# A two-layer recurrent decoder step: mLSTM outputs and head norm token by token, another order of chunks and sample states, RWKV products on VectorE, the end of S5 in three parts

### Which function is being tuned?

```python
def step(carry, xs):                 # mlstm_chunked, one chunk
    b = jnp.cumsum(fc, -1)
    dlog = jnp.where(causal, b[..., :, None] - b[..., None, :] + ic[..., None, :], -jnp.inf)
    inter = b + m[..., None]
    m_t = jnp.maximum(inter, jnp.max(dlog, -1))
    w = jnp.exp(dlog - m_t[..., None])
    s_inter = jnp.exp(inter - m_t)
    qk = jnp.einsum('bhtd,bhsd->bhts', qc, kc) * w
    num = s_inter[..., None] * jnp.einsum('bhvd,bhtd->bhtv', C, qc) + jnp.einsum('bhts,bhsv->bhtv', qk, vc)
    den = s_inter * jnp.einsum('bhd,bhtd->bht', n, qc) + jnp.sum(qk, -1)
    h = num / jnp.maximum(jnp.abs(den), jnp.exp(-m_t))[..., None]
    wl = jnp.exp(b[..., -1:] - b + ic - m_new[..., None])
    dec = jnp.exp(b[..., -1] + m - m_new)
    C_new = dec[..., None, None] * C + jnp.einsum('bhs,bhsv,bhsd->bhvd', wl, vc, kc)
...
hm = head_layer_norm(hm, ln_m_g, None, EPS)     # mean and variance over a head's 128 channels
y_m = o_gate * hm
...
w_log = -softplus(-(w0 + tanh(zs_w) @ w_up)) - 0.5     # RWKV
decay = jnp.exp(-jnp.exp(w_log))
a = jax.nn.sigmoid(a0 + zs_a @ a_up)
kk = kk * lax.rsqrt(jnp.maximum(jnp.sum(kk * kk, -1, keepdims=True), 1e-24))
kr = kr * (1.0 + (a - 1.0) * k_a)
...
ys = jax.nn.gelu(ys)                                   # S5
y_s = ys * jax.nn.sigmoid(jnp.matmul(ys, w_glu))
```

### Which lines change?

The mLSTM's outputs are made with tokens on partitions: per chunk and head one matmul of weights and values into `nd(h, 0)`, one of queries and state into `nd(h, 1)`, one of the state's update into `nd(h, 2)`. ScalarE scales the second by the read scale (`ml_num`), which is now a column per token, VectorE adds the first and updates the state head by head. The denominators, their reciprocal, the mean, the variance and the norm are done per chunk along the row (`norms`, `variances`, `ml_square`, `ml_scale`), and the result is turned back by transposes (`back`) and multiplied by the output gate. The columns that this needs (decays, write, read and floor rows) are made by 19 small matmuls inside the `e_in` projection (`mlstm_columns`, between its tiles). The scores of the next chunk stand behind a chunk's outputs. The broadcasts, the scaled queries and the ones-matmuls of the norm "mn" go; ScalarE multiplies the gain `ln_m_g` into the output gate during the projection.

The eight sample states lie where `x` lay (`xT`); their load waits no more for the projection's end, and `x` is read again by four loads behind the write of those states. The masked keys lie in `hT`. `s5_outputs` no longer waits for the sample states. The three RWKV products of GpSimd are VectorE's; the scale of the log decay goes into ScalarE's exponentials, and the two copies to `PL` go to ScalarE. At the end of S5 one weight tile is loaded before the third quarter, the other with the state's output behind the loop; the gate's matmuls run for quarters 0 and 1, then 2, then 3, and the fourth PSUM copy moves between the gelus.

```diff
...
+Cs = xT[:, :, :].rearrange("p a b -> p (a b)")[:, 0:4128].rearrange("p (h j n) -> p h j n", h=4, j=8)
+hflat = hT[:, :, :].rearrange("p a b -> p (a b)")
+qm = hT[:, 0:4, :]
...
-Km = dring[0:64, 0:2048].rearrange("p (h j n) -> p h j n", h=4, j=4)
-KM_PAIR = (3, 0, 1)
+Km = hflat[0:64, 4 * T:4 * T + 2048].rearrange("p (h j n) -> p h j n", h=4, j=4)
+KM_PAIR = (2, 3, 1)
...
-        if i == SP4 - 1:
-            sp.wait_ge(S("s5_x"), SP4)
-            preload("o_in")
-            out("s5", SO)
+        if i == 2:
+            sp.wait_ge(S("s5_x"), 2)
+            preload("o_in", (0,))
...
+    sp.wait_ge(S("s5_x"), SP4)
+    preload("o_in", (1,))
+    out("s5", SO)
...
-    pool.wait_ge(S("ml_sst"), 8)
...
-    pe.wait_ge(S("s5_gelu"), 3)
     pe.wait_ge(S("s5_yc"), SP4)
-    for k0, k1 in ((0, 3), (3, 4)):
-        if k0:
-            pe.wait_ge(S("s5_gelu"), 4)
+    for k0, k1 in ((0, 2), (2, 3), (3, 4)):
+        pe.wait_ge(S("s5_gelu"), k1)
         for m in (2, 3, 0, 1):
             for a in range(2):
                 for k in range(k0, k1):
                     last = mm(PP[m][:, a, 0:TH], wglu[:, k, m * P:(m + 1) * P],
                               Yf_tok[:, k, a * TH:(a + 1) * TH], k == 0, k == 3)
...
-    s5_y_copy(3)
     for k in range(4):
+        if k == 2:
+            s5_y_copy(3)
...
+    s5_mix(1)
...
-    sp.wait_ge(S("proj_done"), E_TILES)
     sp.dma_start(Csf, d["C"]).then_inc(S("C_in"), 16)
...
+    sp.wait_ge(S("sC_written"), 16)
+    for k in range(4):
+        sp.dma_start(xT[:, 2 * k:2 * k + 2, :], d["x"][:, 2 * k:2 * k + 2, :]).then_inc(X_IN[k], 16)
...
-    for p in range(RP):
-        a, cum, em = (prep[:, k, p % 2, :] for k in (1, 2, 4))
-        pool.wait_ge(S("rw_exp"), p + 1)
-        pool.wait_ge(S("rw_k"), p + 1)
-        tt(G, BK[:, p, 0, :], BK[:, p, 0, :], em, ALU.mult)
-        tt(G, BK[:, p, 1, :], a, em, ALU.mult)
-        tt(G, AR[:, p, 1, :], zr[:, p, :], cum, ALU.mult).then_inc(S("rw_pool"), 1)
...
+    def mlstm_columns():
         pe.wait_ge(S("consts_in"), 16)
+        pe.wait_ge(S("ml_exps"), 9)
         for h in range(MH):
             mm(bank(4)[:, 12 * h:12 * h + 12], sel[:, h, :], r_dec[:, 0:12])
+        for k, r in enumerate((r_w, r_s, r_e)):
+            for c in range(NCH + 1):
+                n = L if c < NCH else NSAMP
+                e = 48 + 20 * k + 4 * c
+                last = mm(bank(4)[0:n, e:e + 4], r[:, L * c:L * c + n], ident[0:4, 0:4])
...
+        def outputs(c):
...
+            if c == NCH:
+                pe.wait_ge(S("C_in"), 16)
             for h in range(MH):
+                if c:
+                    pe.wait_ge(S("ml_state"), 4 * (c - 1) + h + 1)
+                last = mm(nd(h, 0, n), att2[0:n, c % 2, h, 0:n], vaug[0:n, h, :])
                 if c < NCH:
+                    mm(nd(h, 1), zm[:, h, cols], Cst[:, h, :])
+                    last = mm(nd(h, 2), ktok[:, h, :], vaug[:, h, :])
                 else:
                     for j in range(8):
+                        last = mm(nd(h, 1, n), qm[:, h, 64 * j:64 * j + 64], Cs[:, h, j, :], j == 0, j == 7)
+                last.then_inc(S("ml_nd"), 1)
...
+        def back(c):
+            n = span(c)[0]
+            pe.wait_ge(S("hn_std"), HN["mn"] + c + 1)
+            b = bank(c % NCH)
+            for h in range(MH):
+                last = nc.tensor.transpose(b[:, h * n:(h + 1) * n], xc(c)[:, h, :], ident[0:n, 0:n])
+            last.then_inc(S("ml_back"), 1)
+        for s in range(2):
+            pe.wait_ge(FREE[s], USE["e_out"] // 2 + 1)
+        scores(0)
+        tokens(0)
+        for c in range(NCH + 1):
+            outputs(c)
             if c < NCH:
...
+                scores(c + 1)
+                tokens(c + 1)
+        pe.wait_ge(S("e_samples"), 1)
+        pe.wait_ge(S("ml_outc"), 1)
+        for c in range(NCH):
+            back(c)
+        for g in range(8):
+            if g == 2:
+                pe.wait_ge(S("ycat"), NCH)
+            if g >= 3:
+                pe.wait_ge(S("ml_sst"), g - 2)
+            h, j0 = g // 2, 2 * (g % 2)
+            for j in range(2):
+                for a in range(2):
+                    q = slice(32 * a, 32 * a + 32)
+                    last = mm(PP[KM_PAIR[g % 3]][:, a, 129 * j:129 * j + 129], Km[q, h, j0 + j, :],
+                              vaug[q, h, :])
+            last.then_inc(S("ml_supd"), 1)
+            if g == 2:
+                back(NCH)
...
-    project("e_in")
+    project("e_in", None, 11, mlstm_columns)
...
+    def ml_num(c):
+        n = L if c < NCH else NSAMP
+        if c >= 2:
+            act.wait_ge(S("hn_xc"), c - 1)
+        for h in range(MH):
+            act.wait_ge(S("ml_nd"), 4 * c + h + 1)
+            A(num2[0:n, c % 2, h, :], nd(h, 1, n), ACT.Identity, scale=rsc[0:n, c, h:h + 1]).then_inc(
+                S("ml_na"), 1)
...
+    def ml_square(c):
+        n = L if c < NCH else NSAMP
+        act.wait_ge(S("hn_xc"), c + 1)
+        if c:
+            act.wait_ge(S("hn_var"), c)
+        A(sqw[0:n], xc(c), ACT.Square).then_inc(S("hn_sq"), 1)
+    def ml_scale(c0, c1):
+        n = L if c0 < NCH else NSAMP
+        act.wait_ge(S("hn_var"), c1)
+        chain(A(mrst[0:n, c0:c1, :], mvar[0:n, c0:c1, :], ACT.Ln, scale=1.0 / MHD, bias=EPS))
+        chain(A(mrst[0:n, c0:c1, :], mrst[0:n, c0:c1, :], ACT.Exp, scale=-0.5))
+        for c in range(c0, c1):
+            for h in range(MH):
+                last = A(xc(c)[:, h, :], xc(c)[:, h, :], ACT.Identity, scale=mrst[0:n, c, h:h + 1])
+            last.then_inc(S("hn_std"), 1)
+    ml_exp(0)
+    ml_vtok(0)
+    for c in range(NCH + 1):
+        ml_num(c)
+        if c < NCH:
+            ml_exp(c + 1)
+            ml_vtok(c + 1)
+        ml_square(c)
+        if c == NCH - 1:
+            ml_scale(0, NCH)
+    ml_scale(NCH, NCH + 1)
...
-        A(prep[:, 4, p % 2, :], prep[:, 2, p % 2, :], ACT.Exp, scale=-1.0)
-        A(prep[:, 2, p % 2, :], prep[:, 2, p % 2, :], ACT.Exp)
-        A(prep[:, 3, p % 2, :], prep[:, 3, p % 2, :], ACT.Exp).then_inc(S("rw_exp"), 1)
+        A(prep[:, 4, p % 2, :], prep[:, 2, p % 2, :], ACT.Exp, scale=LOG_DECAY)
+        cum = prep[:, 2, p % 2, :]
+        chain(A(cum, cum, ACT.Exp, scale=-LOG_DECAY))
+        A(PL[:, p, 0:8], cum[:, 0:SEQ].rearrange("p (c n) -> p c n", n=LR)[:, :, LR - 1], ACT.Copy)
+        A(PL[:, p, 8:16], cum[:, SEQ:T].rearrange("p (c n) -> p c n", n=8)[:, :, 7], ACT.Copy)
+        A(prep[:, 3, p % 2, :], prep[:, 3, p % 2, :], ACT.Exp, scale=-LOG_DECAY).then_inc(S("rw_exp"), 1)
...
+        def keys(c):
+            dve.wait_ge(S("ml_tok"), c + 1)
             if c < NCH:
+                kp = bank(3).rearrange("p (h n) -> p h n", h=4)
+                tt(V, ktok, kp, bc(wlc[:, c, :], 2, 128), ALU.mult).then_inc(S("ml_tokc"), 1)
+                return
+            dst = qm.rearrange("p h (j x) -> p h j x", x=72)[:, :, :, 0:8]
+            V.tensor_copy(dst, zm[:, 0:4, SEQ:T].rearrange("p h (j n) -> p h j n", j=8)).then_inc(
+                S("ml_tokc"), 1)
+            kp = bank(3)[0:NSAMP].rearrange("p (h n) -> p h n", h=4)
+            chain(tt(V, wlm[0:64, :, 0:4], bc(wlc[0:64, c, :], 2, 4), bc(seqhalf, 1, 4), ALU.mult))
+            for h in range(MH):
+                last = tt(V, Km[:, h], bc(kp[:, h, :], 1, 4), bc(wlm[0:64, h, 0:4], 2, 128), ALU.mult)
+            last.then_inc(S("e_samples"), 1)
+        def outputs(c):
+            n = L if c < NCH else NSAMP
+            for h in range(MH):
+                dve.wait_ge(S("ml_na"), 4 * c + h + 1)
+                x = num2[0:n, c % 2, h, :]
+                ins = tt(V, x, x, nd(h, 0, n), ALU.add)
+                if c < NCH:
+                    ins = stt(Cst[:, h, :], Cst[:, h, :], decb[:, h, c:c + 1], nd(h, 2), ALU.mult, ALU.add)
+                    ins.then_inc(S("ml_state"), 1)
+                elif h == MH - 1:
+                    ins.then_inc(S("ml_outc"), 1)
+        def norms(c):
+            n = L if c < NCH else NSAMP
+            x = num2[0:n, c % 2, :, 0:128]
+            if c < NCH:
+                dve.wait_ge(S("ml_state"), 4 * c + 4)
             else:
...
+                dve.wait_ge(S("ml_outc"), 1)
+            den = num2[0:n, c % 2, :, 128]
+            chain(stt(mden[0:n], den, -1.0, den, ALU.mult, ALU.max))
+            chain(tt(V, mden[0:n], mden[0:n], emc[0:n, c, :], ALU.max))
+            chain(V.reciprocal(mden[0:n], mden[0:n]))
+            chain(tt(V, x, x, bc(mden[0:n], 2, 128), ALU.mult))
+            chain(V.tensor_reduce(msum[0:n, c, :], x, AX.X, ALU.add))
+            stt(xc(c), bc(msum[0:n, c, :], 2, 128), -1.0 / MHD, x, ALU.mult, ALU.add).then_inc(S("hn_xc"), 1)
+        def variances(c):
+            n = L if c < NCH else NSAMP
+            dve.wait_ge(S("hn_sq"), c + 1)
+            V.tensor_reduce(mvar[0:n, c, :], sqw[0:n], AX.X, ALU.add).then_inc(S("hn_var"), 1)
+        def back(c):
+            n, cols = (L, slice(L * c, L * c + L)) if c < NCH else (NSAMP, slice(SEQ, T))
```

(41 more changed lines are left out.)

258 lines of the change are left out of this document (91 added, 167 removed).

### What did one profiled run look like?

One profiled execution on the slowest core, in us unless ns is written; L12 is line 12 of the kernel. 1 busy time (PEld: TensorE's weight loads), 2 busy tenths in 40 slices (PEclk: granted clock), 3 DMA queues, 4 the chain that ended last, 5 costly groups with the idle time before them and its releaser, 6 DMA issues. The chain is left out here.

```text
span 1836.6 us, 35513 instructions
## 1 busy us (share of the span) xinstructions
PE 1671.1 (91%) x15014; PEld 1597.0 (87%) x15014; DVE 1051.8 (57%) x1509; ACT 460.1 (25%) x643; POOL 889.2 (48%) x743
## 2 busy tenths in 40 slices
PE   6999988656899799999989998999899999998996
PEld 5999876426898699999989997987699999998996
DVE  4817722577565577777671326686567777766012
ACT  4001100243112434333330004022233333332001
POOL 4667788623100364444447674620155444445673
PEclk8999966667999899999999999997999999999998
DMA  4222201103300122222222232245412222222222
GB/s 169 80 80 80 95 22 52 46 1 127 114 4 20 43 88 81 80 80 84 87 62 79 84 92 60 69 177 143 124 57 89 80 80 80 82 88 62 79 82 92
DMA packets 50103, 146.73 MB, mean 80 GB/s; under 512 B 17488, under 2 KB 19168, under 8 KB 47840
## 3 DMA queue, kind: packets, MB, share of 16 engines
q1 hardware_dynamic: 50016, 145.55, 25.8%
HBM read 125.22 MB, written 19.13 MB: 79 GB/s over the span
## 5 line engine op out<-in xcount | busy, mean ns | idle before, releaser
L279 PE MATMUL PP<-arena_r,dual_r 128*128 128x288 f32 (+1 forms) x6428 | 1114.5, 298 | 44.6 <-DVE arena_r L266 16.0
L279 PEld LDWEIGHTS PP<-arena_r,dual_r 128*128 128x128 f32 (+1 forms) x6428 | 963.8, 189 | 48.2 <-issue 25.8
L279 PE MATMUL PP<-hT_r,dual_r 128*128 128x288 f32 (+1 forms) x2176 | 645.7, 297 | 0.0
L266 POOL TENSOR_TENSOR dual_r<-w_ring,dual_r 128x1024 fp32r<-128x1024 f32 (+1 forms) x198 | 484.9, 2449 | 18.2 <-ACT dual_r L1878 5.3
L266 POOL TENSOR_TENSOR dual_r<-w_ring,cst 128x1024 fp32r<-128x1024 f32 (+1 forms) x114 | 216.3, 1897 | 500.0 <-PE PP L279 349.8
L279 PEld LDWEIGHTS PP<-hT_r,dual_r 128*128 128x128 f32 (+1 forms) x2176 | 409.0, 188 | 1.4
L269 DVE SCALAR_TENSOR_TENSOR rowbuf<-rowbuf,convp 128x592 f32<-128x592 f32 x176 | 271.3, 1541 | 91.8 <-ACT rowbuf L1901 91.2
L279 PE MATMUL PP<-arena 64*64 64x64 f32 (+6 forms) x3640 | 197.2, 248 | 15.4 <-ACT arena L1971 5.0
L279 PEld LDWEIGHTS PP<-arena 64*64 64x64 f32 (+2 forms) x3640 | 175.1, 142 | 33.8 <-issue 13.3
L1878 ACT ACTIVATE dual_r<-w_ring 128x1024 fp32r<-128x1024 f32 x84 | 89.2, 1062 | 332.5 <-PE PP L279 332.5
L266 DVE TENSOR_TENSOR xT<-PP,xT 128x576 f32<-128x576 f32 x32 | 24.2, 758 | 257.4 <-PE PP L279 257.4
(11 more groups left out here) (256 smaller groups left out, 1424.2 us busy)
## 6 DMA issues: line engine op xcount, KB each, us to landing
w_ring<-in_w SPq DMA_DIRECT2D x150, 512.0 KB, 3.6
w_ring<-in_w_down SPq DMA_DIRECT2D x32, 448.0 KB, 3.3
w_ring<-in_w_down SPq DMA_DIRECT2D x16, 512.0 KB, 3.6
xT<-in_x SPq DMA_DIRECT2D x4, 576.0 KB, 6.8
gy_scratch<-dual SPq DMA_DIRECT2D x1, 2304.0 KB, 12.7
dual<-gy_scratch SPq DMA_DIRECT2D x1, 2304.0 KB, 14.1
out_y<-hT SPq DMA_DIRECT2D x4, 576.0 KB
hT<-in_C SPq DMA_DIRECT2D x1, 2064.0 KB, 7.8
```

Source lines behind the costliest of these rows:

```text
L266: return eng.tensor_tensor(out, a, b, op)
L279: return nc.tensor.matmul(out, lhsT, rhs, start=start, stop=stop)
```

### What were the times without the change?

| what | value |
|---|---|
| median of 3 runs | 1837.22 us (1836.6 to 1838.66) |
| the profiled execution's own time | 1838.41 us |
| its span | 1836.6 us |
| TensorE busy | 1671.1 us (91%) |
| TensorE weight loads busy | 1597.0 us (87%) |
| VectorE busy | 1051.8 us (57%) |
| ScalarE busy | 460.1 us (25%) |
| GpSimd busy | 889.2 us (48%) |
| DMA | 146.73 MB, mean 80 GB/s |

### What was expected?

Between projection and recurrence lie 214 us in which TensorE, VectorE and ScalarE mostly wait for one another in turn. Terms -13.0 - 3 - 27.9 + 5.2 - 5 = -43.7 from 1838.4 give 1794.7, say 1795; range 1771 to 1821.

### What happened to the run time?

The edit saved 2.3% of the run time.

The changed kernel took 1793.63 us, the median of four runs (1791.89 to 1794.53), against 1836.91 for the kernel before in four runs beside it: ratio 0.9766, 95% interval 0.9748 to 0.9785. Run again on another occasion it showed 0.9746 (0.9724 to 0.9768). The forecast was 1795, range 1771 to 1821. The profiled execution took 1794.53, its span is 1792.7; the one before took 1838.41: 43.9 less.

The account below looks back on a forecast made before the run.

Parts of the forecast that it names:

- step 3: mLSTM samples and norm, from sample outputs to RWKV preparation: 40.5 us instead of 68.4, -27.9 (bounds -34 and -18).
- Step 5: End of S5: gate matmuls start earlier in three runs, the last 16 to 1328.5 instead of 1333.3; -5 us (bounds -7 and 0).
- The frame: 214 us between projection and RWKV recurrence, where engines mostly wait in turn and TensorE's clock is low; recurrence keeps its time.
- Step 1: Head, projection to first mLSTM output: columns add 4.1 us, broadcasts and scaled queries go; -13.0 us (bounds -13 and -9).
- Step 2: Four mLSTM chunk steps at 13.0 us each instead of 13.8: -3 us (bounds 9.7 and 15.2 a step).
- +2.8 beside GpSimd: Chunk steps: four norm instructions with two SBUF inputs collide with GpSimd, adding 2.8 us, so 12.5 a step instead of 9.7.
- VectorE's round: Chunk steps: VectorE's variance, norm, small outputs, mask, weights and keys, with ScalarE's square and scaling; 9.7 us alone, 12.5 beside GpSimd.
- Step 4: RWKV preparation up to the first token matmul: 70.2 us instead of 65.0, +5.2 (bounds -8 and +10).
- GpSimd no longer waits: RWKV preparation: GpSimd, not held for the sample states, starts the S5 outputs at 331.5 and is done at 375.
- (c): Rival: heavy collision and slow clock; chunk steps 16.5, samples 48, preparation 75; about 1823 us; chance 0.22.
- (b): Rival: little collision and fast clock; chunk steps 10, samples 34, preparation 57; about 1780 us; chance 0.20.
- (a): The forecast itself, all terms as summed: 1795 us; chance 0.50.

Follow-up runs that it names:

- The first experiment: Changed kernel with the 19 column matmuls of the input projection in four groups between tiles instead of one row; ratio 0.9754 to the kernel before.
- sample-first run: Changed kernel with ScalarE's scaling of the sample numerators ahead of the first normalisation instead of behind it; ratio 0.9741 to the kernel before.

### Why was the prediction right, by its steps?

The sum was met within 1 us, but by luck: only steps 3 and 5 came out near their sizes, and step 3 did so with two errors that cancelled.

**The frame** was right: the gain lies between the projection and the RWKV recurrence, where TensorE's clock is low. By the trace 42.2 of the 43.9 us are there at the first token matmul. They came out of TensorE's busy time; it idles there a little more than before.

**Step 1** was right in form. From the last evacuation to the first outputs are 242.26 - 233.51 = 8.75, forecast 8.7. The columns were mis-sized: 7.65 instead of 4.1, near the 8.1 given for the case that the clock falls, and it did. The first experiment shows that it is the row of small matmuls that does it; in six of ten profiles the cost was 6.2.

**Step 2** was the term furthest off: 9.7 a step on average instead of 13.0. That this is the lower of the two bounds is chance, since no step took it: three took 10.3, and the last 8.0, as it ends with the scores of 64 tokens only, which the sum had not told apart. "+2.8 beside GpSimd" failed: in these steps GpSimd makes small tables, of 32 to 256 columns, and the norm's product took 0.69 to 0.82; with large products beside it the step got 0.6 to 1.3 longer. "VectorE's round" was the wrong bound for the first three steps, in which VectorE idled 1.15 to 1.92 for TensorE before each mask. What sets them is TensorE's outputs (5.3 in the second step) and scores and keys (3.1) at a mean clock of 0.83, then 1.95 of hand-over through mask, exponential, weights and keys. Only in the fourth was VectorE's round the bound. The sign that I gave, outputs 11 to 15 apart, was not met.

**Step 3** was right in total (39.3 for 40.5), with two terms off that cancelled. ScalarE's block took 7.76 where I had 5.7: two table loads ran where my sum held only one, and the 16 scalings took 4.78 for 4.0. The norm of the samples took 2.7 (301.12 to 303.82) where I had 5.7, of which 2.8 for GpSimd beside it; GpSimd stood still from 299.56 to 308.18, waiting for the write of the phases. The sample-first run shows that ScalarE's block lay on the path.

**Step 4** was right in kind and too small, beyond its bound of +10. The lead to the first block took 23.3 instead of 25.3. What failed is "starts the S5 outputs at 331.5 ... done at 375": they started 8.7 later, at 340.22. Of that 3.5 came from the columns, 0.6 from a later start of the projection, 2.2 from a longer wait for the phases (8.62 against 6.44 before) and 2.0 from the making of the phases itself, which took 39.2 (260.32 to 299.56) and 37.3 before; the last 0.4 lie elsewhere. So the overlap lay on the first three blocks, 16.1, 16.4 and 10.4, where I had 15.0, 10.8 and 8.0. "GpSimd no longer waits" earned nothing (the wait put back changed nothing); the price of a collision was nearly right: ten operations a block at 0.8 more each, (16.1 - 7.9) / 10, where I had 0.7.

**Step 5** was right: -4.6 for -5, with the gate done 19.8 behind the scan's matmuls where I had 19.5. Inside it the third gelu came 11.0 behind the scan's end (5.7 before) and the fourth 13.0 (17.1 before), so the gate ran in two pieces of 32 where I had 48 and 16. The transfers and mixes without the three parts lose; the parts without them would gain some 2, an estimate: the fourth gelu would end at 17.7, and 16 matmuls at 0.28 end at 22.2, against 24.3 before. By that, the 4.6 need both.

**Elsewhere** I had nothing, and 3.0 were lost: the lead of 42.2 at the token matmul was 40.9 at the end of the scan's matmuls (1308.99 - 1268.08), and the 45.5 at the start of `o_out` were 43.9 at the end. Their cause stays open; they are within the spread of 7 us that the part behind the token matmul showed above in kernels with the same instructions there.

Of the rivals, (c) had the preparation (75 for 76.9) and (b) the chunk steps (10 for 9.7); half of each came true, and the two halves cancelled. That is why the rival (a) was met without its terms.
